# A transformer block in a new front order: 512 tokens at a time, paced weight conversions, quartered expert loads, and a power on GpSimd for the second norm

### Which function is being tuned?

```python
def reference(x, c, ctx, c_ctx, w_ada, ...):   # x (8, 2048, 1024), ctx (8, 256, 1024), float32
    mod = silu(c) @ w_ada + b_ada;  sh1, sc1, g1, sh2, sc2, g2 = split(mod, 6)
    hc = modulate(rmsnorm(ctx, norm1_g), csh1, csc1);  k_ctx, v_ctx = context_kv(hc, w_in)
    h = modulate(rmsnorm(x, norm1_g), sh1, sc1)
    b, cg, xin, q, k, v, ga, gb = split(h @ w_in)      # 512, 512, 512, 512, 128, 128, 1024, 1024
    ya = (b * (conv3(cg * xin) + b_conv)) @ w_a
    yb = window_attention(rope(q), rope(k), v, k_ctx, v_ctx, sink) @ w_b   # 8 heads, 2 kv heads of 64, +-128
    x = x + g1 * ((sigmoid(ga) * ya + sigmoid(gb) * yb) @ w_o)
    h = modulate(rmsnorm(x, norm2_g), sh2, sc2)
    # top-1 of 4 groups, top-2 of its 8 experts, 32 experts with 256 hidden columns
    x = x + g2 * sum_e combine[:, e] * ((silu(a_e) * u_e) @ w_down[e]),  a_e, u_e = split(h @ w_up[e])
    return rmsnorm(x, final_g)
```

### Which lines change?

The front goes by 512 tokens: the turns of the next 512 and the values stand between the rope units of the current, five units for each 512 tokens (keys of both heads in one unit, four of queries), and heads are paired across the two key heads. The rope tables are made on GpSimd out of a 128x192 table. Modulation weights have two slots. Expert 0's weights are loaded in the front, experts at places 1 to 3 before the experts' stage on ScalarE's queue. 24 experts are converted ahead, at points paced by TensorE's progress; unconverted loads within the experts' stage are cut into four and issued one or two to a step; there are 11 weight buffers and 3 result buffers. The residual tiles have 7 buffers and not 10, the output weight comes in four pieces. The second norm's inverse root is an add and a power of -0.5 on GpSimd.

```diff
-NPC = 22
+NPC = 24
+        def rope_stage():
+            for c in range(4):
+                for r in range(5):
+                    yield "unit", 5 * c + r
+                    if r == 0:
+                        yield "v", c
+                    if c == 0:
+                        if r in (0, 1):
+                            yield "st", (1, r)
+                        if r in (2, 3):
+                            yield "st", (2, r - 2)
+                        if r == 2:
+                            yield "nx", 1
+                        if r in (3, 4):
+                            yield "tr", (1, r - 3)
+                    else:
+                        if r == 0:
+                            yield "nx", c + 1
+                        if r in (1, 3):
+                            yield "tr", (c + 1, r // 2)
+                        if r in (2, 3) and c < 3:
+                            yield "st", (c + 2, r - 2)
-        M2_AT = {(0, 3): 2, (1, 1): 3, (1, 3): 4, (2, 3): 5, (3, 3): 6}
+        M2_CX = {(0, 1): 0, (1, 0): 1, (1, 3): 2, (2, 2): 3, (3, 1): 4}
+        M2_B = {1: 5, 6: 6, 11: 7}
...
+                for j, i in PIECES_AT.get(s, ()):
+                    r0 = expert_of(SEQ[j]) * 128
+                    e.wait_ge(p_dn, 4 * (j - NB) + 4)
+                    e.dma_start(out=wx[j % NB][:, i * 1536:(i + 1) * 1536], in_=wmoe_d[r0:r0 + 128, i * 1536:(i + 1) * 1536]).then_inc(d_wx[j % NB], 16)
...
-            e.wait_ge(p_md, 2)
+            e.wait_ge(p_rp, 3)
             win_load(1, W_CX0)
-            e.wait_ge(p_md, 4)
-            m2_load(0)
...
-            win_load(2, W_CX1)
-            precast(3)
-            e.wait_ge(p_kv, 7)
+            e.wait_ge(p_rp, 6)
+            precast(1)
+            e.wait_ge(p_rp, 9)
+            win_load(2, W_CX1)
+            precast(1)
+            e.wait_ge(p_rp, 13)
+            precast(1)
+            e.wait_ge(p_rp, 16)
+            m2_load(0)
+            precast(1)
+            e.wait_ge(p_rp, 20)
+            win_load(0, W_B)
+            e.wait_ge(v_rp, 20)
+            m2_load(1)
+            precast(1)
+            e.wait_ge(p_md, md_m2(0))
+            m2_load(2)
+            r0 = expert_of(0) * 128
+            e.dma_start(out=wx[0], in_=wmoe_d[r0:r0 + 128, :]).then_inc(d_wx[0], 16)
...
-                if i in (0, 3, 7, 11, 15, 19, 23, 26):
+                if i in (0, 4, 7, 10, 13, 17, 20, 23, 26, 29):
                     precast(1)
...
+                elif what == "sq":
+                    t = arg
+                    e.wait_ge(a_wq, t + 1)
+                    e.tensor_scalar(out=rstd2[:, t:t + 1], in0=ss2[:, t:t + 1], scalar1=1e-6, scalar2=None, op0=ALU.add).then_inc(g_rw, 1)
+                    e.wait_ge(g_rw, 2 * t + 1)
+                    e.tensor_tensor(out=rstd2[:, t:t + 1], in0=rstd2[:, t:t + 1], in1=stat[:, 106:107], op=ALU.pow).then_inc(g_rw, 1)
```

More of the change, by code:

```diff
@@ L62, in rg @@
             return v if dt == BF16 else v.bitcast(dt)
-        O_HT, O_WS, O_QO, O_UC, O_MT, O_KV, O_CS, O_PB, O_TM, O_MD, O_W3 = (
-            0, 36864, 61440, 77824, 94272, 127040, 147776, 155968, 168256, 178560, 194944)
-        assert all(o % 64 == 0 for o in (O_UC, O_MT, O_KV, O_CS, O_PB, O_TM, O_MD, O_W3))
+        O_HT, O_WS, O_QO, O_UC, O_MT, O_KV, O_CS, O_PB, O_TM, O_MD, O_FR, O_W3, O_E = (
+            0, 36864, 61440, 77824, 94272, 127040, 139328, 147520, 159808, 170112, 178304, 180096, 188288)
+        O_LG = O_E + 12288
         HT = rg(O_HT, 8 * 2304).rearrange("p (k n) -> p k n", k=8)
@@ L83, in build_program @@
         qraws = [rg(O_TM + 8192 + i * 1024, 512) for i in range(2)]
-        xn4 = [rg(O_TM + i * 2048, 1024) for i in range(4)]
+        xn = [rg(O_E + i * 2048, 1024) for i in range(6)]
         MD = rg(O_MD, 2048, F32)
-        G1b = MD[:, 0:1024]; G2b = MD[:, 1024:2048]
-        O_FR = O_MD + 8192
+        G1b = MD[:, 1024:2048]; G2b = MD[:, 0:1024]
         wrtf = rg(O_FR, 288, F32).rearrange("p (k n) -> p k n", n=36)
@@ L115, in build_program @@
         d_cc, d_b1, d_id, d_k, d_rc, d_rp, d_mk, d_lf = [sem("d_" + n) for n in ("cc", "b1", "id", "k", "rc", "rp", "mk", "lf")]
+        d_cs, d_mt, d_wot = [sem("d_" + n) for n in ("cs", "mt", "wot")]
         d_x = [sem("d_x%d" % i) for i in range(8)]
@@ L119, in build_program @@
         d_pc = [sem("d_pc%d" % i) for i in range(8)]
-        d_xw = [sem("d_xw%d" % i) for i in range(10)]
+        d_xw = [sem("d_xw%d" % i) for i in range(7)]
         d_hr = [sem("d_hr%d" % i) for i in range(4)]
-        d_wx = [sem("d_wx%d" % i) for i in range(10)]
-        d_wb = [sem("d_wb%d" % i) for i in range(10)]
+        d_wx = [sem("d_wx%d" % i) for i in range(11)]
+        d_wb = [sem("d_wb%d" % i) for i in range(11)]
         d_xg = [sem("d_xg%d" % i) for i in range(3)]
-        d_yb = [sem("d_yb%d" % i) for i in range(2)]
+        d_yb = [sem("d_yb%d" % i) for i in range(3)]
         p_md, p_tr, p_rp, p_rot, p_kv, p_cx, p_b, p_sc, p_gl, p_yl, p_pv = [
@@ L141, in expert_of @@
             return (s % 4) * 8 + s // 4
-        PRE = [s for s in range(2, NE) if s not in (11, 14, 17, 19, 22, 25, 27, 30)]
+        DIRECT = (0, 13, 16, 18, 21, 23, 26, 29)
+        PRE = [s for s in range(NE) if s not in DIRECT]
         assert len(PRE) == NPC
-        SEQ = list(range(10)) + list(range(NE, NE + NST)) + list(range(10, NE))
+        SEQ = list(range(11)) + list(range(NE, NE + NST)) + list(range(11, NE))
         NS = NE + NST
+        NPIECE_W = 4
         BF = [s in PRE for s in SEQ]
         def wx_ready(p):
-            n = sum(BF[q] == BF[p] for q in range(p % 10, p + 1, 10))
-            return (d_wb if BF[p] else d_wx)[p % 10], 16 * n
+            n = sum((NPIECE_W if 0 < SEQ[q] < NE and not BF[q] else 1) for q in range(p % 11, p + 1, 11) if BF[q] == BF[p])
+            return (d_wb if BF[p] else d_wx)[p % 11], 16 * n
         def w8(i):
             return WSr[i].rearrange("p (k n) -> p k n", n=512)
-        Vx5 = Vx.rearrange("p t (b n) -> p t b n", n=64)
+        Vx4 = Vx.rearrange("p t (b n) -> p t b n", n=64)
         pay2 = pay[:].rearrange("p (c two) -> p c two", two=2)
@@ L165, in build_program, with rope_dst, ms_ready @@
         GT = [list(range(g * 4, min(g * 4 + 4, 18))) for g in range(5)]
-        GB = [(0, 1, 2, 3), (4, 5, 6, 0), (1, 2, 3, 4), (5, 6, 0, 1), (2, 3, 4, 5)]
+        TBK = [(4, 5, 2, 3)] + [(4, 5, 4, 5)] * 4
         PAIRS = ((0, 1), (2, 3), (4, 5))
[L168 to L174, removed]
-        M2_AT = {(0, 3): 2, (1, 1): 3, (1, 3): 4, (2, 3): 5, (3, 3): 6}
+        wkv = WSr[3][:, 0:2048].rearrange("p (k n) -> p k n", n=256)
+        MSW = [m.rearrange("p (k n) -> p k n", n=512) for m in (mslot, mslot1)]
+        def rope_dst(u):
+            c, r = divmod(u, 5)
+            return (qT[:, r - 1, :] if r else kT)[:, c * 512:(c + 1) * 512]
+        def rope_stage():
[22 more added lines that the diff above has]
+        M2_B = {1: 5, 6: 6, 11: 7}
+        def ms_ready(n):
+            return (d_mt, 16 * (n // 2 + 1)) if n % 2 else (d_ms, 16 * (n // 2 + 2))
         def md_m2(n):
@@ L306, in build_program @@
         xgT = [rg(12288 + i * 4096, 2048).rearrange("p (k n) -> p k n", n=256) for i in range(2)]
-        yb = [[rg(20480 + (2 * i + h) * 4096, 1024, F32) for h in range(2)] for i in range(2)]
+        yb = [[rg(o + h * 4096, 1024, F32) for h in range(2)] for o in (20480, 28672, 53248)]
+        NY = len(yb)
         FG = rg(36864, 1024, F32)
@@ L311, in build_program @@
         for j in range(NB, NS):
-            LOADS_AT.setdefault((j - NB) * 30 // (NS - 1 - NB), []).append(j)
+            if SEQ[j] in PRE or SEQ[j] >= NE:
+                LOADS_AT.setdefault((j - NB) * 28 // (NS - 1 - NB), []).append(j)
+        PIECES_AT = {}
+        for j in range(NB, NS):
+            if SEQ[j] not in PRE and SEQ[j] < NE:
+                for i in range(NPIECE_W):
+                    s0 = j - NB + 1 + i
+                    while len(PIECES_AT.get(s0, ())) >= 2:
+                        s0 += 1
+                    PIECES_AT.setdefault(s0, []).append((j, i))
         def idx_col(s, h):
@@ L355, in rope_mm @@
[L355 to L373, removed]
+            def turned(g, half):
+                tiles = GT[g]
+                if half == 0:
+                    e.wait_ge(v_xn, tiles[-1] + 1)
+                for kp in (2 * half, 2 * half + 1):
+                    if g and kp >= 2:
+                        e.wait_ge(v_ev if kp % 2 else a_ev, 4 * g + 2)
+                    for k in (2 * kp, 2 * kp + 1):
+                        for i, t in enumerate(tiles):
+                            o0 = (k % 2) * 512 + i * 128
+                            ins = e.transpose(psb[TBK[g][kp]][:, o0:o0 + 128], xn[t % 6][:, k * 128:(k + 1) * 128], identb[:])
+                    ins.then_inc(p_tr, 1)
@@ new lines, in rope_rot, with rope_unit @@
+            def rope_rot(u):
+                if u == 0:
+                    e.wait_ge(d_rp, 16)
+                e.wait_ge(a_qr, u + 1)
```

(203 more changed lines are left out.)

310 lines of the change are left out of this document (133 added, 177 removed).

### What does the profiler show before the change?

The page is one execution under the profiler, slowest core; times in us unless marked ns, Lnnn a source line. Parts: engine busy times, 40 slices in busy tenths (PEclk is TensorE's granted clock), DMA queues, the critical chain, the costliest instruction groups (busy, mean ns, idle before and its releaser), DMA issues. The chain is left out here.

```text
span 1126.6 us, 15447 instructions; the slowest of 8 cores (1087.3 to 1126.6 us)
## 1 busy us (share of the span) xinstructions
PE 729.1 (65%) x5048; PEld 423.2 (38%) x5048; DVE 537.5 (48%) x1012; ACT 398.1 (35%) x715; POOL 329.6 (29%) x309
## 2 busy tenths in 40 slices
PE   0149809468999999889269830466567756877600
PEld 0136304133455555334134420344455544555400
DVE  0165806244378888563025443433454543445525
ACT  0383203112066666137067550222222212222144
POOL 2020000000045554100000336444554555656400
PEclk9969959789999999899679965697889878989855
DMA  8899999977999874899982276599899689999579
GB/s 134 284 234 148 112 137 133 142 106 116 128 119 111 121 113 80 197 161 157 141 278 103 86 152 240 174 224 227 211 203 206 143 189 226 200 206 225 92 208 396
DMA packets 56658, 193.33 MB, mean 172 GB/s; under 512 B 15224, under 2 KB 15608, under 8 KB 51968
## 3 DMA queue, kind: packets, MB, share of 16 engines
q0 software_dynamic: 31088, 103.82, 61.0%
q1 hardware_dynamic: 25216, 88.41, 23.1%
q10 hardware_dynamic: 272, 0.07, 0.0%
HBM read 241.89 MB, written 91.78 MB: 296 GB/s over the span
## 5 line engine op out<-in xcount | busy, mean ns | idle before, releaser
L327 PE MATMUL ps<-s_B 128*128 128x512 bf16 (+1 forms) x1104 | 263.2, 389 | 3.4 <-DVE s_B L1054 3.4
L327 PEld LDWEIGHTS ps<-s_B 128*128 128x128 bf16 x1104 | 106.3, 100 | 133.6 <-issue 27.1
L601 PE MATMUL ps<-s_B 128*128 128x256 bf16 x1088 | 130.2, 280 | 19.4 <-DVE s_B L1129 10.9
L1304 POOL DMA_INDIRECT acc_rows<-s_B,s_slst x64 | 102.3, 1599 | 137.1 <-DVE s_B L1149 100.0
L1149 DVE SCALAR_TENSOR_TENSOR s_B<-ps,s_slst,s_B 128x512 f32<-128x512 f32 x128 | 87.3, 746 | 114.7 <-DMA acc_rows<-s_B,s_slst 97.2
L601 PEld LDWEIGHTS ps<-s_B 128*128 128x128 bf16 x1088 | 108.2, 101 | 46.9 <-issue 30.6
L780 ACT ACTIVATE s_B<-ps,s_B,s_A 128x256 bf16<-128x256 bf16 x136 | 65.7, 563 | 160.2 <-PE ps L587 136.9
L715 ACT ACTIVATE s_B<-ps 128x512 bf16<-128x512 f32 (+1 forms) x184 | 84.5, 536 | 80.0 <-PE ps L457 80.0
L587 PE MATMUL ps<-s_identb,s_B 128*128 128x128 bf16 x544 | 44.0, 246 | 102.1 <-DMA s_B<-h_rows,s_slst 95.9
L1277 POOL DMA_INDIRECT slot_list<-s_pay,s_posi x32 | 31.6, 987 | 207.9 <-DVE s_posi L1046 199.8
L1244 POOL TENSOR_TENSOR s_B<-s_B,s_m 128x512 bf16<-128x512 bf16 x60 | 67.9, 1150 | 71.2 <-ACT s_B L715 71.1
(11 more groups left out here) (177 smaller groups left out, 965.4 us busy)
## 6 DMA issues: line engine op xcount, KB each, us to landing
w_cast<-wmoe POOLq DMA_DIRECT2D x22, 1536.0 KB, 30.0
s_B<-w_cast SPq DMA_DIRECT2D x22, 1536.0 KB, 55.1
s_B<-x SPq DMA_DIRECT2D x32, 512.0 KB, 23.7
s_B<-wmoe POOLq DMA_DIRECT2D x10, 1536.0 KB, 14.5
s_B<-wada POOLq DMA_DIRECT2D x12, 1024.0 KB, 18.9
s_B<-win POOLq DMA_DIRECT2D x8, 1024.0 KB, 28.8
acc_rows<-s_B SPq DMA_DIRECT2D x16, 512.0 KB, 3.2
s_B<-acc_rows SPq DMA_DIRECT2D x16, 512.0 KB, 12.2
```

What stands on the lines that cost most here:

```text
L327: ins = e.matmul(out, lhsT=w[:, k, c0:c0 + n], rhs=x(k), start=k == 0, stop=k == 7)
L601: ins = e.matmul(ps[UB[q]][:, j * 256:(j + 1) * 256], lhsT=wup_v(b)[:, k, c0:c0 + 128], rhs=xgT[s % 2][:, k, :], start=k == 0, stop=k == 7)
L1304: e.indirect_dma_start(out=acc_d, out_offset=bass.IndirectOffsetOnAxis(ap=idx_col(SEQ[p], h)[0], axis=0), in_=yb[p % 2][h], in_offset=None ...
```

### How long did it take before?

| what | before |
|---|---|
| time, median of 3 runs | 1130.41 us (1129.9 to 1130.8) |
| profiled execution: time, span of its slowest core | 1128.38 us, 1126.6 us |
| busy PE, DVE, ACT, POOL | 729.1, 537.5, 398.1, 329.6 us |
| first turn of a tile on PE, first attention product | 53.92 us, 306.59 us |
| granted TensorE clock, mean of the core | 0.856 |
| DMA, mean rate | 172 GB/s, 193.33 MB |
| table loads of ScalarE at lines 738 and 747, between 330 and 790 us | 24 of 1.283 us |

### What was predicted before the run?

The prediction took the kernel up to the attention to be bound by its transfers. From 1130 us it took 30 us off the front, 5 behind the attention and 25 in the experts: 1070 us, range 1035 to 1112 us.

### Faster or slower?

Change in run time: -1.0%.

| | before | after |
|---|---|---|
| time, median of 4 runs | 1130.16 us | 1123.92 us (1113.32 to 1131.35) |
| ratio to before, 95% interval | | 0.9899 (0.985 to 0.9947) |
| profiled execution: time, span of its slowest core | 1128.38, 1126.6 us | 1126.57, 1125.0 us |
| busy PE, DVE, ACT, POOL | 729.1, 537.5, 398.1, 329.6 us | 734.4, 531.2, 356.2, 359.3 us |

A forecast was written before the change was run, and what follows sets the result against it.

The forecast's parts named there:

- The step that failed: Front, up to the attention: last modulation load 15 to 35 us earlier and fewer products behind it, -30 us.
- its price: Front: the converting GpSimd queue's rate, about 151 GB/s while busy, used to turn bytes moved into time.
- the 80 to 90% of the slices' digits: Up to the attention: DMA engines taken as 80 to 90% busy in nearly every profile slice.
- -5 us said: Behind the attention: fewer ScalarE table loads and later inverse roots on GpSimd about cancel, -5 us.
- The stall of 29.6 us at a row store: Behind the attention: one 29.6 us stall for a row store stays likely, as conversions are as many there.
- the waits that were named: Experts: TensorE's 95.9 us for gathered rows, to shrink by about a quarter, and VectorE's 97.2 us for scatters.
- -25 us said: Experts: quartered loads, two fewer of them, and a third result buffer cut waits for gathered rows, -25 us.
- The way to be slower that was named: Transfers give nothing back and GpSimd delays the second norm's rows by 10 us or more: about 1142 us; slower, chance 0.07.

### Why was the prediction wrong?

**The main cause: the transfers were full until the attention, nearly all of them in the one queue of GpSimd, and the new front put more bytes into that queue ahead of the last modulation load, not fewer.** (Behind four first ones the modulation weights come in eight loads, and products that stand ahead of the attention wait for each of them.) Up to the product of that load the queue moved 35.21 MB after and 32.12 MB before, at the same 140.8 GB/s while busy, and the product began 17.5 us later. With the eight weight conversions ahead of that load left out, the attention began at 225.1 us and not 308.3 us (311.0 us on the same chip), and the kernel took 1040.49 us where the kernel before took 1143.63 us on that chip (ratio 0.9092). With the same conversions only moved behind that load the attention began at 225.4 us, and all of the time was lost again behind it, 70 us in one wait of TensorE for a gate weight (82.58 us and not 13.5 us) and 28 us on the way to the experts (ratio 0.9961). So both are shown: the conversions set the front's length, and they cannot be moved to the next stages for free, as the DMA engines are full there too. Whether the queue or the 16 DMA engines behind it were the limit, no run separates; from 90 us to 310 us this queue alone took 97.0% of the engines' time.

**The step that failed.** For the front the prediction said -30 us. It counted 2.5 MB more ahead of the last modulation load, 17 us of the queue at its price, and 1.25 MB less (rope tables, doubled keys), 8 us, and still let that load land 15 to 35 us earlier; by its own prices the load was to land some 9 us later. Its product began 17.5 us later, 299.85 against 282.32 us. The count had missed one conversion: the programs have seven ahead of that load before and eight after. With it the sum is 2.75 MB of 1,024 times 1,024 bytes, 2.9 MB, and the trace has 3.1 MB: 22 us more of busy time of the queue, less 4 us in which it was idle before, which is all that the new order and the second slot gave back there. Against this stand 14 us for the gate products that no longer follow the load (24.3 us to 10.2 us), so the attention began 3.5 us later on the cores shown, 5.1 us in the mean. The prediction credited the work and the waits that TensorE was spared, although it was waiting for transfers there: its waits for VectorE and ScalarE while it turned tiles fell from 35.6 to 5.9 us, and those for modulation weights rose from 86.4 to 111.2 us. It also took the 80 to 90% of the slices' digits for room; a digit of 9 stands for 90% or more, and over the stretch the DMA share was 0.94 before and 1.00 after.

The Trainium skill says why there is only one such queue: in "DMA: Bandwidth & Descriptors", section "SWDGE vs HWDGE vs iDMA", a transfer that converts its type has to be issued from GpSimd, where one queue is allocated. The trace agrees as far as it goes: all conversions and converted loads are issued by GpSimd, and the page has one queue for it, 102.51 MB after.

**The stretch from the attention to the experts: -5 us said, -0.6 us measured, by other parts.** The attention was to stay about as it was, with two conversions more. It did, but the DMA share in it rose from 0.80 to 0.99, and behind it a gate weight came late, one wait of 13.5 us that the kernel before did not have: the first output product came 12 us later in its stage. The stall of 29.6 us at a row store, said to stay, shrank to 16.0 us in two waits, and the stretch behind that product became 13 us shorter. GpSimd's program changed beside it: the inverse root there makes it wait for each norm, and the conversions behind it are issued one at a time from 516.7 us on and no longer as five in 2.9 us at 453.6 us. With the square root back on ScalarE they were again issued in 2.89 us; row stores held ScalarE up for at most 3.2 us, but VectorE waited 30.1 us for output weights, the first output product came 27 us later than on the same chip with the power, the gathered rows 4 us later, and the ratio was 0.9981 (0.9952 to 1.001). So the burst cost one wait of some 30 us in that run; that it was the cause of the 29.6 us in the kernel before, and its pacing what shrank them, is likely and not shown. The 24 table loads of 1.283 us that the change removes show in ScalarE's busy time (398.1 to 356.2 us); with them back the stretch that holds them was not longer.

**The experts: right in direction, half in size, and not by the waits that were named.** -25 us said, -13.3 us measured (368.1 to 354.8 us, mean of the cores, 354.2 us in a repeat). Waits of TensorE for gathered rows were to shrink by a quarter; they went from 95.9 to 110.3 us. Quartered loads are worth 7 to 9 us of the stage (369.4 us with whole loads, against 360.3 and 362.0 us on that chip in the kernels with the front's conversions left out or moved). The third result buffer took away all of VectorE's 97.2 us of waits for scatters and little of the time: with two buffers the stage was 357.7 us, 3.5 us longer in the mean, where single cores differ by up to 18 us from trace to trace, and the kernel no slower, 1116.59 against 1125.86 us, while TensorE waited less for gathers, 81.5 against 97.9 us on one core. What gave the rest of the 13.3 us, two more experts converted ahead or the earlier first weights, was not taken apart.

**The way to be slower that was named** had the right mechanism, transfers that give nothing back. Its other half, the inverse roots on GpSimd delaying the rows of the second norm by 10 us or more, is there as 23.9 us of ScalarE's waits in six, but the rows for the experts came no later for it: 703.4 against 698.9 us, of which 5.1 us are the front's. That the kernel still came out 1% faster is the experts' stage.

### What carries over to other kernels?

Before a reorder is credited, count the bytes in the fullest transfer queue ahead of the load that the stage waits for last, at the rate of that stretch; work spared on an engine that waits for that load is worth only what comes behind it. Take a digit of 9 in a slice to the stages view before you call it room. And where an in-order engine issues transfers between its own instructions, an instruction added there, or taken away, moves when those transfers start.

### What was not expected of the hardware?

Eight conversions of 1,536 KB each, about 12.6 MB written, were worth 83 us of the front to all eight cores, some 150 GB/s, and the reorder alone left the converting queue's rate as it was to a tenth of a GB/s (139.8 and 139.9 up to the attention). The wait that a buffer removes need not be time: on one core VectorE waited 85.9 us for scatters with two buffers and has no such wait with three, at a stage 3.5 us longer in the mean with two and a kernel no slower.
